# P1 seeded in PSUM in place of a VectorE sum, the table work cut in other pieces, and the square sums taken off Pool

## The diff under test

- The product P1 of a round is copied by ScalarE into the PSUM bank of P2 (now two banks in turn), and P2 is accumulated onto it; `dve_c11` is gone, and VectorE multiplies the bank directly with the activated value. In the passes, P1's result is copied back into PSUM ahead of P2, and ScalarE copies the sum out.
- The table work is spread over other places of the rounds, starts one round earlier, and the copies of the turned tables move to ScalarE.
- Pool adds no squares. VectorE adds those of the first output block from step 47 on, in 7 sums; the squares of block 0's residual are kept and added in three sums after the passes; the `stat` and `spread` matmuls stand at other places, those of block 1's output first.
- `act_own(0)` and `dve_own(0)` move behind the residual and the squares of block 1.

```diff
-        X, Y, Z = bank[4:6], bank[6], bank[7]
+        X, Y, Z = bank[4:6], bank[6], (bank[3], bank[7])
...
-        ROW = {2: rpost, 3: rstd[:, cols(0)], 4: std, 5: rstd[:, cols(1)]}
+        ROW = {2: rpost, 3: std, 4: rstd[:, cols(0)], 5: rstd[:, cols(1)]}
+
+        RUN = {2: 0, 3: 1, 5: 2}
+        SUM_AT = {2: 0, 3: 1, 4: 0, 5: 1}
+        squares0 = view(big, 12288, DT, BW)
...
-                pe.wait_ge(sum_done, 7 * (J - 1))
+                if J == 4:
+                    pe.wait_ge(sum0_done, 3)
+                else:
+                    pe.wait_ge(sum_done, 7 * (RUN[J] + 1))
...
-            at = 7 * (J - 2)
+            at = 7 * RUN[J]
             need = {0: at - 1, 1: at, 2: at + 1}.get(m, at + m - 2)
             if need > 0:
                 act.wait_ge(sum_done, need)
             nc.scalar.activation(sq[:, m % 2, :], src, ACT.Square).then_inc(sq_done, 1)
-        def add_square(eng, tensor_tensor, J, m):
-            eng.wait_ge(sq_done, DT * (J - 2) + m + 1)
-            if m == 1 and J >= 4:
-                eng.wait_ge(stat_done, J - 1)
+        def add_square(dve, J, m):
+            dve.wait_ge(sq_done, DT * RUN[J] + m + 1)
+            if m == 1 and J == 5:
+                dve.wait_ge(stat_done, 4)
             if m > 1:
-                eng.wait_ge(sum_done, 7 * (J - 2) + m - 1)
-            tensor_tensor(ssum[:, J % 2, :], sq[:, 0, :] if m == 1 else ssum[:, J % 2, :], sq[:, m % 2, :], ALU.add
-                          ).then_inc(sum_done, 1)
+                dve.wait_ge(sum_done, 7 * RUN[J] + m - 1)
+            total = ssum[:, SUM_AT[J], :]
+            tt(total, sq[:, 0, :] if m == 1 else total, sq[:, m % 2, :], ALU.add).then_inc(sum_done, 1)
+
+        def square0(act, m):
+            nc.scalar.activation(squares0[:, m, :], xres[0][:, m, :], ACT.Square).then_inc(square0_done, 1)
+
+        def add_squares0(dve, level):
+            n = (4, 2, 1)[level]
+            if level == 0:
+                dve.wait_ge(square0_done, DT)
+            else:
+                dve.wait_ge(sum0_done, level)
+            if level == 2:
+                dve.wait_ge(stat_done, 3)
+            out = squares0[:, 0:n, :] if level < 2 else ssum[:, 0:1, :]
+            tt(out, squares0[:, 0:n, :], squares0[:, n:2 * n, :], ALU.add).then_inc(sum0_done, 1)
...
-            return bank[2 * (e % 2) + q]
+            return bank[(0, 1, 3, 7)[2 * (e % 2) + q]]
...
         def pe_round(pe, h):
             i = h - PLAIN
-            pe.wait_ge(c11_done, i)
-            product(pe, Z, split_at(h, "A12"), B21, True)
             pe.wait_ge(p1_done, i + 1)
+            product(pe, Z[h % 2], split_at(h, "A12"), B21, False)
             pe.wait_ge(t_ready, 2)
...
         def act_p1(act, h):
             act.wait_ge(pe_done, product_done(h, "P1"))
-            wait_hid_place(act, h, 1)
-            nc.scalar.activation(p1[h % 2], X[h % 2][:, :], ACT.Copy).then_inc(p1_done, 1)
+            act.wait_ge(hid_made, hid_count(h - 2, 1) if h >= PLAIN + 2 else 2 * PLAIN)
+            nc.scalar.activation(Z[h % 2][:, :], X[h % 2][:, :], ACT.Copy).then_inc(p1_done, 1)
...
-        def dve_c11(dve, h):
-            dve.wait_ge(pe_done, product_done(h, "P2"))
-            dve.wait_ge(p1_done, h - PLAIN + 1)
-            tt(p1[h % 2], p1[h % 2], Z[:, :], ALU.add).then_inc(c11_done, 1)
...
         def dve_hidden(dve, h, b):
             i = h - PLAIN + 1
+            x = hid_place(h, b)
             if b:
                 dve.wait_ge(v0_done, i)
-                dve.wait_ge(c11_done, i)
+                dve.wait_ge(pe_done, product_done(h, "P2"))
+                wait_hid_place(dve, h, 1)
+                tt(x, v0, Z[h % 2][:, :], ALU.mult).then_inc(hid_made, 1)
             else:
                 dve.wait_ge(v1_done, i)
                 dve.wait_ge(c12_done, i)
-            x = hid_place(h, b)
-            tt(x, x, (u3, v0)[b], ALU.mult).then_inc(hid_made, 1)
+                tt(x, x, u3, ALU.mult).then_inc(hid_made, 1)
...
-                    pe.wait_ge(c11_done, HT - PLAIN)
+                    pe.wait_ge(hid_made, hid_count(HT - 1, 1))
                 else:
                     pe.wait_ge(evicted, 4 * (t // PAIRS - 1))
+                    if p == "P2":
+                        pe.wait_ge(p1_seeded, 4)
             pe.wait_ge(w_ready, N_STEP + 2 * t + 2)
             hid = w_hi[(N_STEP + 2 * t + 1) % SPLIT_SLOTS], w_lo[(N_STEP + 2 * t + 1) % SPLIT_SLOTS]
             for m in range(4):
-                fresh = p in ("P1", "P5", "P2") or (p, m) == ("P4", 3)
+                fresh = p in ("P1", "P5") or (p, m) == ("P4", 3)
                 if i == 0 and (p, m) == ("P4", 3):
                     pe.wait_ge(u3_saved, 1)
...
-                 "P7": (0, 4, True), "P2": (1, 0, True)}
+                 "P7": (0, 4, True), "P2": (1, 0, False)}
...
+        def seed_p1(act, m):
+
+            act.wait_ge(evicted, 16)
+            nc.scalar.activation(pass_bank("P2", m)[:, :], acc[1][:, m, :], ACT.Copy).then_inc(p1_seeded, 1)
...
+        def act_turned(act, j):
+            if j:
+                act.wait_ge(tables_stored, 48 * j)
+            for c in range(2):
+                act.wait_ge(pq_turned, 3 * j + c + 1)
+                nc.scalar.activation(bint[:, c].rearrange("p j s -> p (j s)"), TAB[c][:, :], ACT.Copy).then_inc(prep_ev, 1)
...
+        def table_work(dve, st, h, late):
+
+            common = {(3, 0): prep_step_sizes, (3, 1): prep_magnitudes, (4, 0): prep_angles, (5, 0): prep_input_weights,
+                      (5, 1): prep_powers, (6, 1): prep_input_matrix, (7, 0): prep_turned_powers}
+            j, part = divmod(h - 8, 3)
+            if (h, late) == (6, 0):
+                powers(st, 1, 4, 4)
+            elif (h, late) in common:
+                common[h, late](dve, st)
+            elif 0 <= j < 4 and part == 0:
+                prep_inputs(dve, st, j, late)
+            elif 0 <= j < 4 and part == 1:
+                prep_outputs(dve, st, j, late)
+            elif 0 <= j < 4:
+                if not late:
+                    prep_taps(dve, st, j)
+                prep_table(dve, st, j, late)
...
-        RESIDUAL_STEPS = [61 + 3 * i // 2 for i in range(DT + 2)]
+        RESIDUAL_STEPS = [60 + 3 * i // 2 for i in range(DT + 2)]
...
-            for J in (2, 3):
-                for m in range(1, DT):
-                    add_square(pool, nc.gpsimd.tensor_tensor, J, m)
-            for m in range(1, 4):
-                add_square(pool, nc.gpsimd.tensor_tensor, 4, m)
...
+                if h >= 10 and (h - 10) % 3 == 0:
+                    act_turned(act, (h - 10) // 3)
...
-                if h == 5:
+                if h == 4:
                     act_sines(act)
...
-                for p in ("P1", "P5", "P6"):
+                for p in ("P1", "P5", "P6", "P2"):
...
+                if t in (48, 49):
+                    for m in range(2):
+                        seed_p1(act, 2 * (t - 48) + m)
                 if t == 55:
                     save_u3(act)
-                if t in (55, 56):
-                    for m in range(2):
-                        square_out(act, 0, 2 * (t - 53) + m)
+                    for m in range(4, DT):
+                        square_out(act, 0, m)
                 if t == 58:
                     root(act, 2)
-                if t == 60:
+                if t == 59:
                     row(act, 2)
                 if t - 1 in RESIDUAL_STEPS and RESIDUAL_STEPS.index(t - 1) in range(1, DT + 1):
                     m = RESIDUAL_STEPS.index(t - 1) - 1
                     z_hi_part(act, 0, m)
-                    square(act, 3, m, xres[0][:, m, :])
-                if t == STEPS - 2:
-                    for m in range(4):
-                        square_out(act, 1, m)
+                    square0(act, m)
+                if t in (69, 70):
+                    for m in range(2):
+                        square_out(act, 1, 2 * (t - 69) + m)
             step_hi(act, N_SPLITS - 1)
-            square_out(act, 1, 4)
-            square_out(act, 1, 5)
+            for m in range(4, DT):
+                square_out(act, 1, m)
             root(act, 3)
-            square_out(act, 1, 6)
-            square_out(act, 1, 7)
             row(act, 3)
-            act_own(act, 0, range(DT))
             root(act, 4)
+            z_hi_part(act, 1, 0)
+            z_hi_part(act, 1, 1)
             row(act, 4)
-            for m in range(DT):
+            for m in range(2, DT):
                 z_hi_part(act, 1, m)
             for m in range(DT):
                 square(act, 5, m, xres[1][:, m, :])
+            act_own(act, 0, range(DT))
             act_bias(act, 0)
...
                 w_lo_part(dve, h + 1, "A12")
-                dve_c11(dve, h)
                 w_lo_part(dve, h + 1, "S2")
                 w_sum4(dve, h + 1)
                 w_lo_part(dve, h + 1, "S1")
-                if h in early:
-                    early[h]()
+                table_work(dve, st, h, 0)
```

(93 more changed lines are left out.)

## What the kernel has to compute

```python
D_MODEL, SEQ, DEC_SEQ, D_FF, SSM_GROUPS, SSM_STATE = 1024, 1024, 32, 2816, 32, 64

def rms_norm(x, g):
    y = x * lax.rsqrt(jnp.mean(x * x, axis=-1, keepdims=True) + EPS)
    return y * g

def swiglu(h, w_in, w_out):
    a, b = jnp.split(h @ w_in, 2, axis=-1)
    return (jax.nn.silu(a) * b) @ w_out

def encoder_layer(x, h0_re, h0_im, hist, pos0, p):
    h = x + 0.5 * rms_norm(swiglu(rms_norm(x, p["ffn1_pre_g"]), p["ffn1_w_in"], p["ffn1_w_out"]), p["ffn1_post_g"])
    z = rms_norm(h, p["mix_pre_g"])
    proj = z @ p["w_in"] + p["b_in"]
    ...
    # s5_branch: complex powers of exp(lambda * dt) per group and state (the kernel's tables),
    # pool_branch, gates, w_out, and the second rms_norm/swiglu
```

## The kernel as it stood

| what | us |
|---|---|
| median of 3 runs | 1021.05 |
| the profiled execution | 1018.64 |
| its span on the slowest core (core 1) | 1016.5 |
| PE busy | 964.9 (95%) |
| VectorE (DVE) busy | 647.5 (64%) |
| ScalarE (ACT) busy | 349.1 (34%) |
| GpSimd (POOL) busy | 90.0 (9%) |

### One profiled run, no edit

One profiled execution on the slowest core, in us unless ns is written; L12 is line 12 of the kernel. 1 busy time (PEld: TensorE's weight loads), 2 busy tenths in 40 slices (PEclk: granted clock), 3 DMA queues, 4 the chain that ended last, 5 costly groups with the idle time before them and its releaser, 6 DMA issues.

```text
span 1016.5 us, 14149 instructions; the slowest of 8 cores (1009.0 to 1016.5 us)
## 1 busy us (share of the span) xinstructions
PE 964.9 (95%) x5240; PEld 833.1 (82%) x5240; DVE 647.5 (64%) x1201; ACT 349.1 (34%) x648; POOL 90.0 (9%) x202
## 2 busy tenths in 40 slices
PE   7999999979999999999999999898898799899997
PEld 7788788858888788877788888786788799899997
DVE  1795777978887969874497666589664954232202
ACT  3662333223332333333255454456452012210100
POOL 0000003930000000000000001214006100000000
PEclk7899999999999999999999999899899799899999
DMA  8212523324452634638997564453079968878870
GB/s 259 80 37 77 179 65 114 94 86 133 108 138 99 183 115 130 176 112 163 312 286 229 156 218 145 139 162 113 1 258 241 326 189 249 312 250 289 280 263 23
DMA packets 82773, 172.54 MB, mean 170 GB/s; under 512 B 13456, under 2 KB 27280, under 8 KB 82192
## 3 DMA queue, kind: packets, MB, share of 16 engines
q1 hardware_dynamic: 80976, 169.25, 54.6%
q10 hardware_dynamic: 1728, 2.38, 0.6%
HBM read 141.61 MB, written 32.08 MB: 171 GB/s over the span
## 4 chain that ended last, share of the span: by engine, by line
PE 73%; DVE 14%; POOL 5%; issue 3%; ACT 1%; DMA 1%; SPq 1%; DVEq 0%; ACTq 0%; POOLq 0%
PE bank L510 17%; PE bank L511 17%; PE bank L512 17%; PE bank L1688 8%; PE bank L1714 4%; PE bank L1295 3%; DVE ring_parts_sb L404 2%; PE bank L1598 1%; PE bank L1629 1%; PE bank L540 1%; POOL big_own_sb L606 1%; PE bank L584 1%; DMA raw_reg_sb<-w_out 1%; ACT ring_parts_sb L399 1%; DMA x_reg_sb<-x 1%
## 5 line engine op out<-in xcount | busy, mean ns | idle before, releaser
L510 PE MATMUL bank<-big_parts_sb,ring_parts_sb 128*128 128x512 f32 x692 | 274.2, 396 | 14.7 <-ACT tb_sb L795 6.7
L511 PE MATMUL bank<-big_parts_sb,ring_parts_sb 128*128 128x512 f32 x692 | 271.8, 393 | 0.0
L512 PE MATMUL bank<-big_parts_sb,ring_parts_sb 128*128 128x512 f32 x692 | 271.5, 392 | 0.0
L404 DVE TENSOR_TENSOR ring_parts_sb<-raw_reg_sb,ring_parts_sb 128x512 fp32r<-128x512 f32 x255 | 181.0, 725 | 125.1 <-ACT ring_parts_sb L399 124.1
L399 ACT ACTIVATE ring_parts_sb<-raw_reg_sb 128x512 fp32r<-128x512 f32 x255 | 154.2, 624 | 132.1 <-PE bank L512 91.1
L510 PEld LDWEIGHTS bank<-big_parts_sb,ring_parts_sb 128*128 128x128 f32 x692 | 131.5, 190 | 46.6 <-ACT tb_sb L795 10.0
L512 PEld LDWEIGHTS bank<-big_parts_sb,ring_parts_sb 128*128 128x128 f32 x692 | 131.3, 190 | 28.0
L511 PEld LDWEIGHTS bank<-big_parts_sb,ring_parts_sb 128*128 128x128 f32 x692 | 131.3, 190 | 26.8
L510 PE MATMUL bank<-ring_parts_sb 128*128 128x512 f32 x308 | 122.1, 396 | 4.6 <-DVE ring_parts_sb L404 4.6
L511 PE MATMUL bank<-ring_parts_sb 128*128 128x512 f32 x308 | 121.5, 395 | 0.0
L512 PE MATMUL bank<-ring_parts_sb 128*128 128x512 f32 x308 | 121.3, 394 | 0.0
(11 more groups left out here) (266 smaller groups left out, 992.8 us busy)
## 6 DMA issues: line engine op xcount, KB each, us to landing
big_own_sb<-w_own SPq DMA_DIRECT2D x103, 512.0 KB, 5.3
raw_reg_sb<-w_gv SPq DMA_DIRECT2D x44, 512.0 KB, 4.2
raw_reg_sb<-hid_dram SPq DMA_DIRECT2D x77, 256.0 KB, 3.9
raw_reg_sb<-w_out SPq DMA_DIRECT2D x55, 256.0 KB, 2.9
tables_dram<-x_reg_sb SPq DMA_DIRECT2D x12, 512.0 KB, 6.7
hid_dram<-ta_sb SPq DMA_DIRECT2D x22, 256.0 KB, 5.0
hid_dram<-gates_reg_sb SPq DMA_DIRECT2D x22, 256.0 KB, 4.3
hid_dram<-ring_own_sb SPq DMA_DIRECT2D x22, 256.0 KB, 4.6
```

Source lines behind the costliest of these rows:

```text
L404: tt(w_lo[i], src, w_hi[i].bitcast(F32), ALU.subtract).then_inc(w_ready, 1)
L510: nc.tensor.matmul(out, ll, rh_, start=first, stop=False, skip_group_check=again)
L511: nc.tensor.matmul(out, lh, rh_, start=False, stop=False, skip_group_check=again)
L512: return nc.tensor.matmul(out, lh, rl, start=False, stop=last, skip_group_check=again)
```

## A guess before measuring

The prediction took TensorE, busy 95% of the span, to bound the kernel. Its terms, 7 + 2 + 5 + 6 - 3 = 17 us off, less one for an earlier start of the tables, gave 1021 - 16 = 1005 us, range 998 to 1014.

## Measured

Run time went down by 2.7%.

The changed kernel takes 994.74 us (median) against 1020.69 us for the kernel before. The ratio is 0.9732, 95% interval 0.9706 to 0.9758: 27 us off, where 16 were forecast and 1005 us, with a range down to 998, was named. The medians are over all six executions of each kernel, while the ratio leaves out the three (two of the changed kernel, one of the kernel before) in which some cores ran at a lower clock, so it gives 27 us and the medians 26. The profiled execution took 995.58 us; its slowest core is again core 1, with a span of 993.8 us against 1016.5.

What follows compares the result with a forecast made beforehand.

Steps and rivals of the forecast that it cites:

- TensorE bounds the kernel, and only waits count: Whole kernel: TensorE is busy 95% of the span; VectorE's dropped sum costs nothing itself, only the waits it ends count.
- The rounds: 7 us for the wait on C22, 2 us for U2 waits, one taken off: Rounds, 200 to 250 us: 6.2 us idle and about 1 of clock go; 2 of 6.7 U2; one off for earlier tables.
- The passes: 5 of 6 us: Passes, first `stat`: 2.8 us wait for Pool's sums and 3.3 us of clock after it; 5 us taken off.
- The tail: 6 of 8.5 us, 3 given back: End of passes: 5.9 us idle, 2.6 of clock; 6 come back, 3 are lost at last statistics or table loads.
- The rival, P1's copy in front of P2: 19 rounds: P2 waits 1.7 us each for P1's copy, 32 us more, about 1037 us; chance of slower 0.05.

## Looking back

### Why the prediction was wrong

**The main cause of the outcome.** The change takes 27 us off because eleven waits of TensorE end, and because its clock no longer falls after them. Two of the three parts do all of it. With the table work alone cut in other pieces and started earlier, the rounds went from 455.3 to 441.5 us. With the square sums alone taken off Pool and the norm's matmuls moved, the passes went from 222.7 to 214.7 us and the norm stage from 57.3 to 52.1 (medians of six cores). The part that gives the change its name, P1 in PSUM in place of the VectorE sum C11, brought nothing beside them: without it the kernel takes 996.74 us, with it 995.78, at ratios of 0.9730 and 0.9739 to the kernel before, with intervals that overlap almost wholly. On core 1, PE waits between 100 us and the start of the mixing block fell from 24.5 to 6.5 us, and the windows there lose some 8 us less to the clock; that is 26 of the 29.9 us that this core is ahead there.

**The step that failed.** The mechanism of the prediction, TensorE's waits and the clock behind them, held. What failed is the size of its terms: it took 8 us for the rounds, 5 for the passes and 3 net for the tail and what follows it, and they measured 12.2, 8.0 and 5.1. The largest miss is in the rounds. The waits for ScalarE's copy of the product U2 were put at 2 us, and the part of the table work that ended nearly all of them was worth 5.2. The clock behind the wait on VectorE's sum C22 was put at 1 us, and it was 3.3 on five of eight cores.

**TensorE bounds the kernel, and only waits count.** This held: VectorE got 21.4 us less to do, and with the C11 sum alone removed the kernel took 1055.14 us against 1056.28 on the same chip.

**The rounds: 7 us for the wait on C22, 2 us for U2 waits, one taken off.** (In a round ScalarE copies the product U2 out of PSUM and VectorE makes the sum C22, and TensorE waits for both. Pool's turn chain is its work for the SSM's tables, for which VectorE waits in turn.) The mechanism was right: with only the start of the turn chain moved a round earlier, the 5.1 us wait went, the clock fall with it, and the rounds were 8.6 us shorter. The size was off in two terms. The clock after that wait was put at 1 us, by a window of core 1 that showed 0.97 of 50 us; over 55 us around the wait it was 0.97 on three cores and 0.94 on five, core 0 among them, and 0.06 of 55 us is 3.3 us. And of the U2 waits 2 of 6.7 us were taken; the rest of the table part, with its even pieces, ended all but one of 1.6 us and shortened the rounds by another 5.2 us. One error ran the other way: the 6.2 us of idle time in the window of the C22 wait already held one U2 wait of 1.2 us. The rounds brought 12.2 us in place of the 8.

**The passes: 5 of 6 us.** The wait for Pool's sums (2.8 us) and the clock after it (3.3 us) went whole, so the discount of 1 us was wrong. Missing from the sum was a third term, two waits for VectorE's low parts near 690 us. Core 1 of the kernel before, 645 to 706 us:

```profile
PE bank L561 <- POOL big_own_sb L606: 2.8, 1, 2.8
PE bank L510 <- DVE ring_parts_sb L404: 2.3, 2, 1.2
```

Nobody waits for Pool there, so the sum left them out; VectorE was late. With the square sums taken off Pool and given to VectorE these waits were gone, and the residual's first step took 746 ns in place of 1089. With the C11 part alone, Pool still adding squares, they shrank from 2.3 to 0.2 us on core 0; there VectorE no longer adds the P2 pass. So either relief of VectorE ends these waits, and the second brings nothing more: beside the other two parts the passes took 215.3 us without the C11 part and 214.9 with it. The passes brought 8.0 us in place of the 5.

**The tail: 6 of 8.5 us, 3 given back.** The step read the 7.5 us of waits for the reciprocal as both in the tail, though the window that it put them in has only 5.9 us of idle time. Core 1 of the kernel before, 706 to 765 us:

```profile
PE bank L584 <- DVE small_sb L579: 4.0, 1, 4.0
PE bank L561 <- POOL big_own_sb L606: 0.8, 1, 0.8
```

Only one wait, of 4.0 us, is there; the other, 3.5 us, is in the start of the kernel, and the changed kernel still has it. The gain came near all the same (6.8 us), since the sum went by the window and not by these waits: the 4.8 us of waits in the stage fell to 0.9, and the clock fall (0.87 of 20 us, 2.6 us) went too. The give-back was put at 3 us: by the last statistics, where no wait is seen (the 0.9 us stand before the first one), or at table loads, where the median core lost 1.7 us. Core 1 lost 7.1 us there (78.0 to 85.1), with 5.6, 2.7 and 2.3 us of waits for table loads where it had 3.0, 3.2 and 1.5, and with the clock at 0.84 of 85 us in place of 0.87 of 78, 3.5 us more, which hides a part of the gain in a look at that core alone.

**The rival, P1's copy in front of P2.** It was to cost 1.7 us in each of 19 rounds. It costs once: 2.6 us at the first copy, which now waits until VectorE has made the last plain hidden tile, in place of a 1.6 us wait on U2, and a fall of the clock. With this part alone the rounds were 1.9 us longer. In the other rounds there is no wait for the copy.

In sum 8 + 5 + 3 = 16 us were forecast and 12.2 + 8.0 + 6.8 - 1.7 = 25.3 us are found in the median core's stages. The three gains had the right sign, and each was too small: waits were discounted or left out that the change ended, and the clock behind the C22 wait was read on a core that showed little of it. The step given back was put too high, 3 us for 1.7.

### What to carry to other kernels

Price a wait of TensorE as its idle time and the stretch at the lower clock behind it, read over several cores, since the fall differs from core to core. When a change has several parts, find the rows that each part can end before adding discounts, and count a wait that two parts can end only once: here a table schedule and the engine that adds squares carried all of it, and the sum taken off VectorE nothing. Place each wait in time before counting it: a total over the span can hold one that the change never touches.

### What the runs showed of the hardware

A wait costs TensorE more than itself: the window from 205 to 260 us on core 0 held 5.1 us of idle time and a clock of 0.94, and moving one chain gave back 8.6 us. A wait of 1.6 us near 100 us was followed by no fall (clock 1.00 from 90 to 130 us), one of 2.6 us at the same place by one (0.96).

Pool slows VectorE's steps with two SBUF inputs while it works itself: a low part took 828 ns on average from 665 to 700 us with Pool adding squares and 687 ns without, the residual's first step 1089 and 746 ns. The averages mix steps beside a sum of Pool and steps between them. One beside it, and the next after it, core 0 of the kernel before (start, us, what):

```profile
683.64 1.67 POOL L606 TENSOR_TENSOR big_own_sb<-big_own_sb 128x512 f32<-128x512 f32 x1 [6.77 <-ACT big_own_sb L598]
```

```profile
684.07 1.78 DVE L924 SCALAR_TENSOR_TENSOR ta_sb<-big_own_sb,vecs_sb 128x512 f32<-128x512 f32 x1
685.77 0.68 DVE L930 SCALAR_TENSOR_TENSOR x_reg_sb<-ta_sb,x_reg_sb 128x512 f32<-128x512 f32 x1
```

VectorE's adds with one input in PSUM took 677 ns in the kernel before and 681 with Pool idle. The Trainium skill says why, in "SBUF — State Buffer", section "Who interferes with whom": a VectorE instruction with two SBUF inputs reads the second through an interface that it shares with GpSimd, and whoever is second waits for the whole instruction of the other. The rows agree: the step of 1.78 us ends after Pool's sum does, at 685.31 us.

One chip ran the last stage, the same instructions in each kernel, in about 150 us on every core in place of 138. From 880 to 960 us core 0 had a granted clock of 0.99 in the kernel before on another chip:

```profile
880.00:960.00 80.00, 79.92 (x684) 79.75 (x684) 19.64 (x64) 8.32 (x23) 0.00 (x0) 0.99 0.80 265
```

and of 0.88 in the kernel with the squares and norm part alone on the slower one:

```profile
880.00:960.00 80.00, 79.92 (x614) 79.75 (x614) 18.64 (x61) 7.99 (x22) 0.00 (x0) 0.88 0.76 242
```

PE is busy 79.92 us in both and got 684 matmuls done in one and 614 in the other: a busy share of TensorE says nothing of its speed. The 0.88 is itself a mean of stretches; core 0 of the same run:

```profile
890.00:902.00 12.00, 12.00 (x88) 12.00 (x87) 2.55 (x9) 0.95 (x3) 0.00 (x0) 0.81 0.80 247
904.00:909.00 5.00, 5.00 (x45) 5.00 (x44) 1.04 (x4) 0.32 (x1) 0.00 (x0) 1.00 0.81 279
```

Why this chip grants less was not tried.
